# Decoder layer on one core: out projection by token tiles, the routing, the bias matmuls, and 72 matmuls that nobody reads

## The diff under test

The out projection goes by token tile: for each tile both halves of the columns, with the four weight chunks in four buffer pairs at once. The LayerNorm of a tile, its transposes and its router matmuls stand between the matmuls of later tiles. GpSimd no longer splits chunks nor builds one-hot rows; VectorE does. The first LayerNorm is two fused VectorE operations behind the statistics instead of steps on ScalarE, VectorE and GpSimd. `keep_running(n)` issues n matmuls of bfloat16 constants, 128 x 512, into a bank that is free: 12, 4, 14, 14 and 28 of them. The bias rows of an expert are loaded by small DMAs into partitions 0, 32, 64 and 96, and the bias is a matmul of three rows that starts the accumulation; the six of them stand together at chunk 8 of the expert before (two gate biases of the next expert, four of this one). The GLA score matmuls run with the head as the inner loop. `x1` takes the place of `x_tok`, and `x1T` and `w_r` lie elsewhere.

```diff
+def mix_slot(c):
+
+    return c % 2 if c < W_OUT + 2 else c - W_OUT
...
-POOL_MIX = range(11, 18)
+POOL_MIX = ()
...
+            bias_of = bias_dram.rearrange("q (e c) n -> e q (c n)", c=4)
+
+            def bias_rows(w, e=None, gate_of=None):
+
+
+                for b in range(6):
+                    of = gate_of if b < 2 else e
+                    if of is None:
+                        continue
+                    g = b % 4
+                    src = bias_of[of, :, b * 512:b * 512 + 512] if isinstance(of, int) else \
+                        bias_of[bass.ds(of, 1), :, b * 512:b * 512 + 512].rearrange("e q n -> (e q) n")
+                    sp.dma_start(bias_row[32 * g:32 * g + 3, b // 4, :], src).then_inc(w.bias_in, 16)
...
-                for h in range(HEADS):
-                    for t in range(TT):
+                for t in range(TT):
+                    for h in range(HEADS):
                         last = pe.matmul(bank[4 + h][:, t * P:(t + 1) * P], k[DK * h:DK * h + DK, t * P:(t + 1) * P],
                                          q[DK * h:DK * h + DK, t * P:(t + 1) * P], start=True, stop=True)
...
-            for n in range(4):
-                weights(W_OUT + n)
-                if n == 0:
-                    pe.wait_ge(proj_read, GATE + 24)
-                if n == 2:
-                    pe.wait_ge(up_read, 3 * KT)
-                for t in range(TT):
+            def out_half(t, half):
+                b = bank[2 * (t % 2) + half]
+                if t >= 2:
+                    pe.wait_ge(sum_read, 2 * t + half - 3)
+                for n in (2 * half, 2 * half + 1):
+                    if t == 0:
+                        weights(W_OUT + n)
                     for k in range(4):
                         kk = n % 2 * 4 + k
                         pe.wait_ge(merged_lo_ready, kk + 1)
-                        last = split3(bank[n // 2 * 4 + t][:, :],
-                                      merged_hi[:, kk, t * P:(t + 1) * P], merged_lo[:, kk, t * P:(t + 1) * P],
-                                      w_hi[n % 2][:, k * 512:(k + 1) * 512], w_lo[n % 2][:, k * 512:(k + 1) * 512],
+                        last = split3(b[:, :], merged_hi[:, kk, t * P:(t + 1) * P], merged_lo[:, kk, t * P:(t + 1) * P],
+                                      w_hi[n][:, k * 512:(k + 1) * 512], w_lo[n][:, k * 512:(k + 1) * 512],
                                       kk == 0, kk == KT - 1)
-                    last.then_inc(used if t == TT - 1 else out_tile, 1)
-
+                if t == TT - 1 and half == 1:
+                    last.then_inc(used, 4)
+                else:
+                    last.then_inc(out_tile, 1)
 
             def x1_transposes(t):
-                pe.wait_ge(x1_ready, t + 1)
                 for h in range(2):
                     n = 2 * t + h
-                    if n >= 4:
-                        pe.wait_ge(x1T_read, n - 3)
+                    pe.wait_ge(x1_ready, n + 1)
+                    if n >= 2:
+                        pe.wait_ge(x1T_read, n - 1)
                     for k in range(4):
-                        last = transpose(bank[n % 4][:, k * P:(k + 1) * P], x1[:, t, (4 * h + k) * P:(4 * h + k + 1) * P])
+                        last = transpose(bank[4 + h][:, k * P:(k + 1) * P], x1[:, t, (4 * h + k) * P:(4 * h + k + 1) * P])
                     last.then_inc(x1T_done, 1)
 
             def router(t):
                 pe.wait_ge(x1T_read, 2 * t + 2)
                 for k in range(KT):
-                    last = pe.matmul(bank[4 if t < TT - 1 else 7][:, t * E:(t + 1) * E], x1T[:, k, t * P:(t + 1) * P],
+                    last = pe.matmul(bank[6 if t < TT - 1 else 7][:, t * E:(t + 1) * E], x1T[:, k, t * P:(t + 1) * P],
                                      w_r[:, k, :], start=k == 0, stop=k == KT - 1)
                 if t >= TT - 2:
                     last.then_inc(logit_done, 1)
 
-            pe.wait_ge(w_r_in, 16)
-            x1_transposes(0)
-            x1_transposes(1)
-            router(0)
-            for t in range(2, TT):
-                x1_transposes(t)
-                router(t - 1)
+            pe.wait_ge(proj_read, GATE + 24)
+            for t in range(TT):
+                out_half(t, 0)
+                if t == 1:
+                    pe.wait_ge(w_r_in, 16)
+                    pe.wait_ge(up_read, 3 * KT)
+                if t >= 2:
+                    router(t - 2)
+                out_half(t, 1)
+                if t:
+                    x1_transposes(t - 1)
+            def keep_running(n):
+
+                for _ in range(n):
+                    pe.matmul(bank[0][:, :], ident_b, cst_b[:, 0:4 * P], start=True, stop=True)
+
+            router(TT - 2)
+            pe.wait_ge(sum_read, 2 * TT - 2)
+            keep_running(12)
+            x1_transposes(TT - 1)
+            keep_running(4)
             router(TT - 1)
+            keep_running(14)
 
             pe.wait_ge(hits_ready, 1)
             for t in range(TT):
...
+            def bias(b, start):
+                g = b % 4
+                pe.matmul(bank[b][:, :], ones_b[32 * g:32 * g + 3, :], bias_row[32 * g:32 * g + 3, b // 4, :],
+                          start=start, stop=False)
...
 -                if m == 3:
-                    for b in range(2):
-                        o = (2 * half + b) * 512
-                        pe.matmul(banks[b][:, :], pick[:, bass.ds(expert_no, 1)].to_broadcast([96, P]),
-                                  bias3[:, o:o + 512], start=False, stop=False)
...
                    if j >= 10:
                         if j == 10:
                             pe.wait_ge(first.tr_lo, e * 4 + 3)
-                            if not start:
-                                pe.wait_ge(first.y_copied, e)
                         split_ready(e, j)
-                        down(j - 10, j % 4, e).then_inc(first.used, 1)
+                        down(j - 10, j % 4).then_inc(first.used, 1)
                         continue
                     if j == 0:
                         pe.wait_ge(first.tr_lo, 1 if start else e * 4)
-                        if not start:
-                            pe.wait_ge(first.glu_read, e * 2 - 1)
+                        if start:
+                            pe.wait_ge(first.bias_in, 32)
+                            for b in (0, 1):
+                                bias(b, start=True)
                     if j == 2:
                         pe.wait_ge(first.tr_lo, 2 if start else e * 4 + 1)
                     if j == 6 and not start:
                         pe.wait_ge(first.glu_read, e * 2)
                     split_ready(e, j)
-                    gate_up(e, j // 6, j % 6, e).then_inc(first.used, 1)
+                    if j == 8:
+                        pe.wait_ge(first.bias_in, 96 * E if last_one else e * 96 + 128)
+                        pe.wait_ge(first.glu_read, e * 2 + 1)
+                        if not start:
+                            pe.wait_ge(first.y_copied, e)
+                        for b in (2, 3) if last_one else (0, 1, 2, 3):
+                            bias(b, start=b < 2)
+                        for b in (4, 5):
+                            bias(b, start=True)
+                    gate_up(j // 6, j % 6).then_inc(first.used, 1)
...
+            pe.wait_ge(route_ready, 1)
+            keep_running(28)
...
-                A(w_hi[c % 2][:, 0:n], raw[c % RAW_MIX][:, 0:n], ACT.Copy).then_inc(m_hi, 1)
+                A(w_hi[mix_slot(c)][:, 0:n], raw[c % RAW_MIX][:, 0:n], ACT.Copy).then_inc(m_hi, 1)
...
+            high(W_OUT + 2)
+            high(W_OUT + 3)
...
+            root(0)
+            for t in range(TT):
+                for h in range(2):
+                    act_e.wait_ge(x1T_done, 2 * t + h + 1)
+                    A(x1T[:, 4 * h:4 * h + 4, t * P:(t + 1) * P], bank[4 + h][:, :].rearrange("p (k n) -> p k n", k=4),
+                      ACT.Copy).then_inc(x1T_read, 1)
+                if t < TT - 1:
+                    root(t + 1)
+            act_e.wait_ge(used, N_MIX)
+            place_high(0, 0)
+            place_high(0, 1)
             act_e.wait_ge(top_ready, 1)
             A(exp4[:, :, :], exp4[:, :, :], ACT.Exp).then_inc(gate_exp, 1)
+            place_high(0, 2)
+            place_high(0, 3)
+
             def xe_high(w, h, src):
                 A(xe_hi[:, 4 * h:4 * h + 4, :], src[:, :].rearrange("p (k n) -> p k n", k=4), ACT.Copy)\
                     .then_inc(w.tr_hi, 1)
...
+            low(W_OUT + 2)
+            low(W_OUT + 3)
...
+            def residual(t, half):
                 cols = slice(512 * half, 512 * half + 512)
-                link(STT(x1[:, t, cols], x_tok[:, t, cols], ALPHA, bank[4 * half + t][:, :], ALU.mult, ALU.add))
+                n = 2 * t + half
+                dve.wait_ge(*((out_tile, n + 1) if n < 2 * TT - 1 else (used, N_MIX)))
```

(108 more changed lines are left out.)

99 lines of the change are left out of this document (31 added, 68 removed).

## The program it belongs to

```python
m = mixer(x, ...)                      # ends in merged @ w_out, 1024 x 1024
x = layer_norm(ALPHA * x + m, ln1_g, ln1_b)
logits = x @ w_router + b_router       # 32 experts
top_v, top_i = lax.top_k(logits, 4)
gates = jax.nn.softmax(top_v)
def expert_block(xb, e):
    h = xb @ w_gu[e] + b_gu[e]         # 1024 -> 2048
    gate = jnp.minimum(h[:, 0::2], 7.0)
    upv = jnp.clip(h[:, 1::2], -7.0, 7.0)
    act = (upv + 1.0) * (gate * jax.nn.sigmoid(1.702 * gate))
    return act @ w_dn[e] + b_dn[e]     # 1024 -> 1024
f = sum over the 4 chosen experts of gate * expert_block
x = layer_norm(ALPHA * x + f, ln2_g, ln2_b)
```

## Baseline

| | before |
|---|---|
| median of 3 executions | 1681.52 us |
| lowest and highest | 1676.84, 1683.17 us |
| the profiled execution: time, span | 1681.12 us, 1679.3 us |
| TensorE matmul busy | 1593.4 us (95%) |
| VectorE busy | 1336.6 us (80%) |
| ScalarE busy | 1033.2 us (62%) |
| GpSimd busy | 439.3 us (26%) |
| mean granted TensorE clock | 0.969 |

### Its profile

How to read it: one execution, slowest core, us unless ns; L and a number is a source line. 1 busy time by engine, 2 the same in 40 slices (tenths; PEclk the granted TensorE clock), 3 DMA queues, 4 the chain that set the end, 5 groups by cost and what they waited for, 6 DMA issues and landing times.

```text
span 1679.3 us, 21739 instructions
## 1 busy us (share of the span) xinstructions
PE 1593.4 (95%) x7456; PEld 1282.4 (76%) x7457; DVE 1336.6 (80%) x1130; ACT 1033.2 (62%) x899; POOL 439.3 (26%) x325
## 2 busy tenths in 40 slices
PE   7999999999959999999999999999999999999991
PEld 5787666888847888888888888888888888888871
DVE  4654343544649999999999999999999999999994
ACT  4424334332417777777777777777777777777770
POOL 3001122100222343222442222442223432223420
PEclk9899999999769999999999999999999999999996
DMA  7122011225729999999999999999999999999943
GB/s 292 51 76 75 26 51 51 100 99 203 268 113 339 409 389 379 374 378 376 361 369 374 374 383 375 367 359 377 375 380 370 371 364 383 371 383 371 367 141 113
DMA packets 75504, 477.58 MB, mean 284 GB/s; under 512 B 12200, under 2 KB 13112, under 8 KB 22424
## 3 DMA queue, kind: packets, MB, share of 16 engines
q1 hardware_dynamic: 65096, 451.83, 69.7%
q0 software_dynamic: 10368, 25.20, 6.5%
HBM read 463.80 MB, written 24.19 MB: 291 GB/s over the span
## 4 chain that ended last, share of the span: by engine, by line
PE 89%; DVE 6%; ACT 2%; DMA 1%; issue 1%; SPq 0%; POOLq 0%; POOL 0%; ACTq 0%; DVEq 0%
PE bank L770 14%; PE bank L773 14%; PE bank L771 14%; PE bank L788 7%; PE bank L789 7%; PE bank L791 7%; PE bank L525 5%; PE bank L527 5%; PE bank L526 5%; PE bank L530 4%; PE bank L764 2%; PE bank L643 1%; PE bank L579 1%; PE bank L667 1%; DVE probs L1300 1%; DVE w_lo L1353 1%
## 5 line engine op out<-in xcount | busy, mean ns | idle before, releaser
L1353 DVE TENSOR_TENSOR w_lo<-raw,w_hi 128x2048 fp32r<-128x2048 f32 x382 | 862.6, 2287 | 50.4 <-ACT w_hi L1055 50.4
L1055 ACT ACTIVATE w_hi<-raw 128x2048 fp32r<-128x2048 f32 x384 | 731.6, 1914 | 145.9 <-PE bank L773 97.1
L770 PE MATMUL bank<-w_hi,xe_hi 128*128 128x512 f32 x1024 | 419.0, 409 | 1.9 <-DVE w_lo L1353 1.4
L771 PE MATMUL bank<-w_lo,xe_hi 128*128 128x512 f32 x1024 | 400.4, 391 | 0.0
L773 PE MATMUL bank<-w_hi,xe_lo 128*128 128x512 f32 x1024 | 317.1, 391 | 0.0
L770 PEld LDWEIGHTS bank<-w_hi,xe_hi 128*128 128x128 f32 x1024 | 193.1, 189 | 46.8 <-issue 1.8
L773 PEld LDWEIGHTS bank<-w_hi,xe_lo 128*128 128x128 f32 x1024 | 192.8, 188 | 41.5
L771 PEld LDWEIGHTS bank<-w_lo,xe_hi 128*128 128x128 f32 x1024 | 193.4, 189 | 37.8
L1616 POOL COPY six_now<-row_ix 128x1 int32 (+1 forms) x32 | 34.9, 1090 | 706.2 <-ACT y_sb L1093 706.2
L788 PE MATMUL bank<-w_hi,aT_hi 128*128 128x512 f32 x512 | 205.6, 402 | 1.5 <-DVE aT_lo L1440 1.5
L789 PE MATMUL bank<-w_lo,aT_hi 128*128 128x512 f32 x512 | 199.5, 390 | 0.0
(11 more groups left out here) (231 smaller groups left out, 1900.8 us busy)
## 6 DMA issues: line engine op xcount, KB each, us to landing
raw<-in_wexp SPq DMA_DIRECT2D x384, 1024.0 KB, 7.5
raw<-in_wmix SPq DMA_DIRECT2D x29, 1024.0 KB, 4.8
xT_in<-in_xT SPq DMA_DIRECT2D x4, 512.0 KB, 7.3
x_tok<-in_x SPq DMA_DIRECT2D x1, 2048.0 KB, 7.7
x_scratch<-x SPq DMA_DIRECT2D x4, 512.0 KB, 4.0
end_x<-acc_scratch SPq DMA_DIRECT2D x4, 512.0 KB, 5.0
out<-ln_t SPq DMA_DIRECT2D x4, 512.0 KB, 2.6
bias_scratch<-bias_parts SPq DMA_DIRECT2D x1, 576.0 KB, 4.6
```

The costliest lines, as they stand in the source:

```text
L770: pe.matmul(banks[b][:, :], xe_hi[:, k, :], w_hi[s][:, cols[b]], start=k == 0, stop=False)
L771: pe.matmul(banks[b][:, :], xe_hi[:, k, :], w_lo[s][:, cols[b]], start=False, stop=False)
L1055: A(w_hi[j % 4][:, :], raw[j][:, :], ACT.Copy).then_inc(first.hi, 1)
L1353: TTO(w_lo[j % 4][:, :], raw[j][:, :], w_hi[j % 4][:, :].bitcast(F32), ALU.subtract)\
```

## Forecast, written ahead of the run

The prediction took TensorE to bound the experts and a chain of short steps the routing. Routing 9, bias matmuls 24 and scores 5 sum to 38 us off 1681.5, giving 1644 us; range 1628 to 1675.

## Timing with the edit

New time over old: 0.984, so faster.

The kernel after takes 1654.34 us (median of 4 runs, 1648.84 to 1654.93) against 1680.07 us (4 runs) for the kernel before: ratio 0.984, 95% interval 0.981 to 0.9869. It is faster by 26 us, or 1.6%; forecast were 1644 us and 38 us, so the sign is right and the size is two thirds.

What follows compares the result with a forecast made beforehand.

Steps and rivals of the forecast that it cites:

- Bias matmuls in four row groups: Experts: groups overlap, so six matmuls cost the time of two, 0.9 us less per expert, times 32 = 29, counted as 24.
- The deduction of 5 us for VectorE's small slack: Experts: VectorE has 4.7% of slack, so of 29 us from the bias matmuls only 24 were counted.
- The scores: GLA score matmuls in the mixer: with the row group changing each time they give another 5 of 22 us.
- The routing: From out projection to first expert: index table at 470 instead of 480.5 us, about 9 us saved with the clock.
- The stall of the first token tile for the second weight chunk: Out projection: tile 0 wants the chunk at 397.7 us, but it is split only at 404.2, a stall of 6.5 us.
- transposes and router ahead of the last tile: Out projection: about 4 us of this work moves ahead of the last token tile.
- the building of `row_of`: Routing, on VectorE: 4.25 us beside a GpSimd split, 0.7 without that split.
- the way from the out projection to the index table: Routing: transposes and router of three tiles leave the chain; the table comes at 470 instead of 480.5 us.
- The gather of the first expert's rows: Behind the index table: it hides the 28 matmuls at full clock; at half clock 6 of their 12 us are exposed.
- The 28 matmuls behind the table: Before the first expert: 6 us at full clock, hidden under the gather, but 12 at half clock, 6 of them exposed.
- The earlier wait for the copy of the previous expert's output: Experts: TensorE waits three chunks earlier; with 1 us lost per expert and no overlap 1700 us; chance of slower 0.04.

## Looking back

### Why the prediction had the right sign and two thirds of the size

The change takes 26 us off 1680, forecast were 38. The main cause of the gain is that matmuls that use different row groups and different banks run at the same time. It acts in two places. In the experts the next full-height matmul starts 0.54 us after the first of the six bias matmuls, which have 3 rows each and lie in four row groups. With all six put in one row group and nothing else changed it started after 1.39 us, and the kernel took 1681.9 us instead of 1654.3. In the mixer the score matmuls, 32 rows each, now change their row group and bank every time: 32 of them took 1.17 us instead of 2.82, and with that loop order alone the old kernel took 1670.6 us instead of 1681.2. The Trainium skill says so in "TensorE: Matmul & The Clock Gate", section "Part 3: Packing small matmuls — row/col tiling": small matmuls in different row groups overlap, four of 32 rows and 512 columns at 3.07 times the speed. This case's trace agrees in kind, with 1.39 to 0.54 us for six.

Point by point:

- **Bias matmuls in four row groups, forecast to cost the time of two: 0.9 us less per expert, 29 in all, of which 24 were counted.** The mechanism was right, the size too large. The time from one expert to the next went from 35.90 to 35.29 us, 0.61 us or 20 us in all. In the profiled execution of 1654.73 us the stage as a whole lost 17.5 us, and in one of 1648.94 us, in which the clock stayed full in the last expert, 20.3. The six themselves cost a little over two full-height matmuls, 0.54 us against 2 x 0.227. What was left out are the edges: the last pair of full-height matmuls ahead of the six starts 0.54 us before them, where such a pair takes 0.455 elsewhere, and the first full-height one behind them holds 0.34 us instead of 0.227. Together that is 0.74 us for the six, not 0.45, against 1.33 before. The deduction of 5 us for VectorE's small slack was not what took it: TensorE was busy in 300 of 300 us and VectorE in 290.
- **The scores, forecast to give 5 of 22 us.** Too small: 10.6 us alone. 22.5 us of matmuls shrank by 13.2, and only part came back as waits for VectorE. The hint for it was in the trace, since 32-row matmuls took 0.088 us where full ones took 0.109.
- **The routing, forecast to save 9 us at the start of the experts.** This is the step that failed: from the first out projection matmul to the first expert matmul it takes 96.4 us instead of 93.6, 2.8 us more (1.5 more in the execution of 1648.94 us). Its terms:
  - The stall of the first token tile for the second weight chunk was put at 6.5 us and measured 6.38. What was missed is that the clock falls in it: the nine matmuls behind it (392.40 to 396.38 us, granted clock 0.50) took 4.0 us instead of 2.0. With 5.0 us of transposes and router ahead of the last tile instead of 4, the out projection grew by 13.9 us, not 10.5.
  - One VectorE step, the building of `row_of`, was expected to fall from 4.25 to 0.7 us without a GpSimd split beside it, and took 0.68. Still the way from the out projection to the index table shrank by 16.7 us, where the forecast needed 21. Twelve of the unread matmuls stand between the ready `x1` of the last tile and its transposes, and the clock fell to 0.50 among them: they delay the transposes by 3.5 us. Where the clock stayed full, in the execution of 1648.94 us, it was 1.8 us, and the table came 1.7 us sooner. With none of the 72 in the kernel it came only 0.9 us sooner, as router and one-hot matmuls then ran at half clock. The rest of the 4.3 us of shortfall, over half of it, was not traced to a step.
  - The gather of the first expert's rows was taken over at its old 5.6 us behind the table. It took 11.0: the copy of the indices 2.07 us instead of 0.19, the GpSimd part of the gather 2.75 instead of 1.13, both while VectorE splits chunks, and the loads of the next expert beside it another 2.1 us. With these loads held back the gather landed 5.8 us after its issue instead of 7.9.
- **The 28 matmuls behind the table, forecast at 6 us at full clock and 12 at half.** They took 9 us (465.9 to 474.9 us), partly at each, and hid under the late gather. But behind 2 us of waiting and a second wait between the transposes and the first expert matmul, the clock was at 0.50 from 480 to 484 us, as before it had been from 488 to 494. Where the gather came in time to leave no wait behind the 28 (the loads held back), the clock was 1.00 there. Without any of the 72 the kernel took 1652.95 us as the median of nine runs, with them 1653.1: they buy nothing that these runs could measure.
- **The earlier wait for the copy of the previous expert's output, feared at 1 us per expert and 1700 us for the kernel.** It cost nothing: TensorE has no idle time at all from 700 to 1000, 1000 to 1300 and 1300 to 1600 us. (The terms given for that case, 1681.5 less 9 plus 32, add up to 1704.)

So the total came nearer than its parts: the scores gave twice what was counted, and by luck that made good about half of what the routing fell short by.

The Trainium skill bears on the gather too. "SBUF — State Buffer", section "SBUF: two separate sides", says that VectorE and GpSimd share one pair of ports, which whichever comes first holds for its whole instruction; a VectorE operation with two SBUF inputs, as the splits are, takes it against a GpSimd operation that reads SBUF. This case's trace agrees for the index copy: beside a split it took 2.07 us and was done 0.05 us after the split was, and the copies that met no split took 0.18 to 0.20. The GpSimd part of the gather took 2.75 instead of 1.13 us beside two more splits. That the port is the cause was argued from the overlap in time; no run here moved the splits alone.

What stays open: whether the 7 split chunks that went from GpSimd to VectorE did anything for the mixer (at most 1.6 us of its 11.9); whether score matmuls that change the row group but not the bank would overlap as well, since the run changed both together; and what decides whether a run ends near 1649 or 1654 us. That the clock drops in the last expert in the one and not in the other is seen, but not why.

### What to carry to other kernels

Before judging what a change is named for, list every matmul whose row count or row group it touches, and multiply by how often it runs: six small matmuls that overlap in each of 32 experts gave 27 us over the same six in a row (and about 20 over the three pairs of before), and a loop order in the mixer 11, while the rebuilt routing gave nothing. When work is moved ahead into a dense stretch, price the waits that it creates there, with the clock that each of them costs, and look for what now runs at the same time as the DMA at its end. Unread matmuls in a wait left TensorE's clock full at the next real work only where they reached up to it; with 2 us of waiting behind them it fell to half. And any that stand ahead of a ready operand delay it: here that took back most of what the clock gave.

### What the runs showed that was not expected

- A set of overlapping small matmuls has edges: 0.54 us for six of 512 columns, and another 0.2 us at the full-height matmuls before and behind them.
- Six bias matmuls of 3 rows in one row group and six banks cost as much as full ones (1.39 us, 0.23 each), so neither few rows nor different banks alone save anything.
- The same program ends near 1649 or near 1654 us, and the clock differs in two places: in the last expert it falls or not (0.66 to 0.74 or 1.00 from 1611 to 1616 us), and in the first one it rises sooner or later.
- A copy of 128 indices on GpSimd took 2.07 us instead of 0.19 when VectorE was splitting a chunk, and was done when the split was.
